# Ten slices of a projection product inside the index stage, and weight splits on GpSimd

**Profile.** One profiled execution on the slowest core, in us unless ns is written; L12 is line 12 of the kernel. 1 busy time (PEld: TensorE's weight loads), 2 busy tenths in 40 slices (PEclk: granted clock), 3 DMA queues, 4 the chain that ended last, 5 costly groups with the idle time before them and its releaser, 6 DMA issues.

```text
span 1640.6 us, 25912 instructions
## 1 busy us (share of the span) xinstructions
PE 1597.5 (97%) x11138; PEld 1536.2 (94%) x11138; DVE 923.1 (56%) x1295; ACT 632.7 (39%) x976; POOL 166.2 (10%) x269
## 2 busy tenths in 40 slices
PE   7899899899999999999999999999999999999998
PEld 7479757799999999999999999999999999999998
DVE  5478697446663466346657525546652566256643
ACT  6458636534331233123454442334321333133441
POOL 1000000021110011001112101121100111001200
PEclk9999999999999999999999999999999999999999
DMA  6101572121222222211322212321221222211221
GB/s 222 56 35 70 202 262 80 52 78 52 78 78 78 78 78 78 78 57 67 110 78 86 91 62 89 109 78 52 78 88 69 77 78 78 78 63 61 109 94 49
DMA packets 27427, 141.43 MB, mean 86 GB/s; under 512 B 3392, under 2 KB 7104, under 8 KB 14128
## 3 DMA queue, kind: packets, MB, share of 16 engines
q1 hardware_dynamic: 25520, 131.61, 22.7%
q10 hardware_dynamic: 1024, 5.35, 1.0%
q0 software_dynamic: 768, 2.81, 0.5%
HBM read 134.19 MB, written 5.43 MB: 85 GB/s over the span
## 4 chain that ended last, share of the span: by engine, by line
PE 92%; DVE 5%; ACT 2%; issue 1%; DMA 0%; SPq 0%; ACTq 0%; DVEq 0%
PE psum L662 73%; PE psum L713 9%; PE psum L753 2%; DVE score_p L1414 1%; DVE best L1408 1%; PE psum L611 1%; DVE stat L1290 1%; PE psum L702 1%; PE psum L566 1%; PE psum L531 1%; PE psum L829 0%; DMA xT<-in_xT 0%; PE psum L791 0%; PE psum L727 0%; PE psum L618 0%
## 5 line engine op out<-in xcount | busy, mean ns | idle before, releaser
L662 PE MATMUL psum<-a_hi,w_hi 128*128 128x320 f32 (+2 forms) x1440 | 331.0, 311 | 4.1 <-DVE a_lo L1342 2.2
L662 PE MATMUL psum<-a_lo,w_hi 128*128 128x320 f32 (+2 forms) x1440 | 329.5, 310 | 0.0
L662 PE MATMUL psum<-a_hi,w_lo 128*128 128x320 f32 (+2 forms) x1440 | 329.3, 310 | 0.0
L662 PE MATMUL psum<-g_hi,w_hi 128*128 128x320 f32 (+2 forms) x1312 | 299.5, 309 | 0.4
L662 PE MATMUL psum<-g_lo,w_hi 128*128 128x320 f32 (+2 forms) x1312 | 298.8, 309 | 0.0
L662 PE MATMUL psum<-g_hi,w_lo 128*128 128x320 f32 (+2 forms) x1312 | 298.7, 309 | 0.0
L1336 DVE TENSOR_TENSOR w_lo<-w_raw,w_hi 128x2048 fp32r<-128x2048 f32 (+1 forms) x101 | 227.2, 2249 | 119.5 <-ACT w_hi L1009 119.2
L662 PEld LDWEIGHTS psum<-a_hi,w_hi 128*128 128x128 f32 x1440 | 252.4, 189 | 5.5 <-issue 3.4
L1009 ACT ACTIVATE w_hi<-w_raw 128x2048 fp32r<-128x2048 f32 (+2 forms) x102 | 189.5, 1858 | 173.6 <-PE psum L662 171.8
L662 PEld LDWEIGHTS psum<-a_lo,w_hi 128*128 128x128 f32 x1440 | 252.6, 189 | 0.0
L662 PEld LDWEIGHTS psum<-a_hi,w_lo 128*128 128x128 f32 x1440 | 252.5, 189 | 0.0
(11 more groups left out here) (221 smaller groups left out, 1821.7 us busy)
## 6 DMA issues: line engine op xcount, KB each, us to landing
w_raw<-in_weights SPq DMA_DIRECT2D x93, 1024.0 KB, 4.8
key_b<-in_keyT SPq DMA_DIRECT2D x8, 1024.0 KB, 7.0
w_raw<-in_weights SPq DMA_DIRECT2D x8, 768.0 KB, 4.2
val_b<-in_val ACTq DMA_DIRECT2D x5, 1024.0 KB, 4.8
val_b<-in_val SPq DMA_DIRECT2D x3, 1024.0 KB, 11.6
xT<-in_xT SPq DMA_DIRECT2D x2, 1280.0 KB, 7.7
out_yT<-xT SPq DMA_DIRECT2D x8, 320.0 KB, 2.2
kidx_b<-in_kidxT SPq DMA_DIRECT2D x8, 256.0 KB, 4.1
```

Source lines behind the costliest of these rows:

```text
L662: last = pe.matmul(psum[:, 2 * j + bank, 0:t1 - t0], w[:, k, P * j:P * j + P], x[:, k, t0:t1], start=(k == 0 and n == 0), stop=(k == K - 1 ...
```

**Starting point.**

- time, median of 3 runs: 1641.79 us (1640.59 to 1642.63)
- span of the profiled execution: 1640.6 us
- PE busy: 1597.5 us (97%)
- PEld busy: 1536.2 us (94%)
- DVE busy: 923.1 us (56%)
- ACT busy: 632.7 us (39%)
- POOL busy: 166.2 us (10%)

**Task.**

```python
def attn_project(h, w_in, q_g, k_g, pos):
    z = h @ w_in                       # 1024 -> 1024 q, 256 k, 256 v, 512 qi, 64 ki, 8 wi
    ...
    q = partial_rope(rms_norm(q, q_g), pos)
    k = partial_rope(rms_norm(k, k_g), pos)
    qi = partial_rope(qi, pos)
    ki = partial_rope(ki, pos)[:, :, 0]
    return q, k, v, qi, ki, wi

def sparse_attend(q, qi, wi, q_pos, k, v, ki, k_sel):
    s = jnp.einsum('bqhd,bkd->bqhk', qi, ki) * (IDX_DIM ** -0.5)
    score = jnp.einsum('bqhk,bqh->bqk', jax.nn.relu(s), wi * (N_IDX_HEADS ** -0.5))
    ...
    _, idx = lax.top_k(score, k_sel)   # then softmax attention over the chosen keys
```

**Change tried.** TensorE makes the product of unit 3 (the first q unit) in ten slices of 12 matmuls, half a row tile's product each, at ten places in the index stage: four around the first four pairs of index matmuls, and six behind steps of the loop over samples. Its results lie in PSUM bank 0 for the first two tiles, and in bank 7 for the other three. ScalarE takes them out in three groups (take_q). The rounding of unit 4's weights and their lower part move into the index stage too. GpSimd makes the lower parts of units 5 to 8, which VectorE made before.

```diff
@@ -85,6 +85,10 @@
 QI, KI, Q, KU, V = (0, 2), 1, 3, 7, 8
 ZSTART = [ZQI, ZKI, ZQI + WU, ZQ, ZQ + WU, ZQ + 2 * WU, ZQ + 3 * WU, ZK, ZV]
 INDEX_AFTER = 2
+BESIDE = INDEX_AFTER + 1
+GROUPS = ((0, 1), (2, 3), (4,))
+GROUP_BANK = (0, 7, 7)
+SLICES = {(0, 0): (2, 0), (0, 2): (2, 1), (1, 0): (3, 0), (1, 2): (3, 1), (3, 0): (4, 0), (3, 2): (4, 1)}
 WKI = ZEND - ZKI
 WIDTH = [D if k == PC else WKI if (name, i) == ("qkv", KI) else WU for name, i, k in UNITS]
 OFFSET = [0]
@@ -238,9 +242,9 @@
         NU = len(UNITS)
         FIRST = {name: BASE[name] for name, _ in PH}
         LAST = {name: BASE[name] + len(ks) - 1 for name, ks in PH}
-        by_pool = [KI]
+        by_pool = [KI] + list(range(BESIDE + 2, V + 1))
         by_proj = [u for u, (name, _, k) in enumerate(UNITS) if k == PC]
-        products_of = [KC if u in by_proj else 2 for u in range(NU)]
+        products_of = [KC if u in by_proj else 3 if u == BESIDE else 2 for u in range(NU)]
         by_act = [u for u, (name, _, _) in enumerate(UNITS) if name in ("qkv", "gmlp_v")]
         by_dve = [u for u in range(NU) if u not in by_act and u not in by_proj]
         off_part = [sum(PARTS[:q]) for q in range(len(PARTS))]
@@ -253,7 +257,7 @@
         w_lo_ready, n_w_lo_ready = sem("w_lo_ready"), counts([u for u in range(NU) if u not in by_pool])
         w_lo_pool, n_w_lo_pool = sem("w_lo_pool"), counts(by_pool)
         product, n_product = sem("product"), counts([(u, j) for u in range(NU) for j in range(products_of[u])])
-        free_act, n_free_act = sem("free_act"), counts([(u, j) for u in by_act for j in range(2)])
+        free_act, n_free_act = sem("free_act"), counts([(u, j) for u in by_act for j in range(products_of[u])])
         free_dve, n_free_dve = sem("free_dve"), counts([(u, j) for u in by_dve for j in range(2)])
         op_keys = [(s, n) for s in OPERANDS for n in range(KC)]
         op_hi, n_op_hi = sem("op_hi"), counts(op_keys)
@@ -489,8 +493,9 @@
             sp.wait_ge(s_y, 16 * KC)
 
 
-        def index_pe(pe, turn):
-
+        def index_pe(pe, turn, part_q):
+
+            part_q(0, 0)
             pe.wait_ge(free_act, n_free_act[INDEX_AFTER, 1])
             pe.wait_ge(turned_out, n_turned_out[KI, 0])
 
@@ -536,7 +541,10 @@
                 if n == 1:
                     turn(INDEX_AFTER, 0)
                     turn(INDEX_AFTER, 1)
+                if n < 3:
+                    part_q((n + 1) // 2, (n + 1) % 2)
             pe.wait_ge(turned_out, n_turned_out[INDEX_AFTER, 1])
+            pe.wait_ge(free_act, n_free_act[BESIDE, 0])
             for m in range(NB // 2):
                 for c, (k0, w) in enumerate(chunks(KEYS)):
                     samples(m, c, k0, w)
@@ -544,6 +552,8 @@
                         sel(m - 1, c, k0, w)
                     if c:
                         head_pair(PAIRS_AHEAD + 2 * m + c - 1)
+                    if (m, c) in SLICES:
+                        part_q(*SLICES[m, c])
             for c, (k0, w) in enumerate(chunks(KEYS)):
                 sel(NB // 2 - 1, c, k0, w)
 
@@ -684,7 +694,7 @@
                     lower_part(pe, u)
                 for j, tiles in enumerate((range(4), (4,))):
                     free(u, j)
-                    if u == INDEX_AFTER + 1 and j:
+                    if u == BESIDE + 1 and j:
                         pe.wait_ge(relu_p_ready, len(n_relu_p_ready))
                     if ready and j == 0:
                         for k in range(KC):
@@ -715,6 +725,26 @@
                     last.then_inc(product, 1)
                     extra(u, j)
 
+            def part_q(t, half):
+
+                u = BESIDE
+                wh = w_hi(u)[:, :].rearrange("p (k c) -> p k c", k=KC)
+                wl = w_lo(u)[:, :].rearrange("p (k c) -> p k c", k=KC)
+                g = t // 2
+                if half == 0 and t == GROUPS[g][0]:
+                    if g == 0:
+                        lower_part(pe, u)
+                        free(u, 0)
+                    elif g > 1:
+                        pe.wait_ge(free_act, n_free_act[u, g - 1])
+                out = psum[:, GROUP_BANK[g], WU * (t % 2):WU * (t % 2) + WU]
+                for k in range(KC // 2 * half, KC // 2 * half + KC // 2):
+                    for n, (x, ww) in enumerate(((a_hi_0, wh), (a_hi_0, wl), (a_lo_0, wh))):
+                        last = pe.matmul(out, x[:, k, P * t:P * t + P], ww[:, k, :],
+                                         start=(k == 0 and n == 0), stop=(k == KC - 1 and n == 2), skip_group_check=True)
+                if half and t == GROUPS[g][-1]:
+                    last.then_inc(product, 1)
+
             def product_ki(u, hi, lo):
 
                 wh = w_hi(u)[:, 0:KC * WKI].rearrange("p (k c) -> p k c", k=KC)
@@ -836,10 +866,10 @@
             for i in range(9):
                 if i == KI:
                     product_ki(i, a_hi_0, a_lo_0)
-                else:
+                elif i != BESIDE:
                     product_a(i, a_hi_0, a_lo_0, operand("mix0") if i == 0 else None)
                 if i == INDEX_AFTER:
-                    index_pe(pe, turn)
+                    index_pe(pe, turn, part_q)
             attention_pe(pe)
             for i in range(4):
                 product_b(FIRST["attn_out"] + i, a_hi, a_lo, T // 2, operand("attn") if i == 0 else None)
@@ -864,7 +894,7 @@
                     product_b(FIRST[f"ple{l}"] + 1 + i, up_hi[l], up_lo[l], T // 2, operand(f"ple{l}") if i == 0 else None)
 
 
-        def index_act(act, turn_out, take_scores):
+        def index_act(act, turn_out, take_q, split_hi, take_scores):
 
             def relu_pair(i):
                 for n in (2 * i, 2 * i + 1):
@@ -880,6 +910,7 @@
                     turn_out(INDEX_AFTER, 0)
                     turn_out(INDEX_AFTER, 1)
                 relu_pair(i)
+            take_q(0)
             for m in range(NB // 2):
                 for c, (k0, w) in enumerate(chunks(KEYS)):
                     act.wait_ge(idx_s_ready, n_idx_s_ready[m, c, 0])
@@ -889,6 +920,11 @@
                                    scale=DI ** -0.5).then_inc(relu_s_act, 1)
                     if c:
                         relu_pair(PAIRS_AHEAD + 2 * m + c - 1)
+                    if (m, c) == (1, 1):
+                        split_hi(BESIDE + 1)
+                    if (m, c) == (2, 0):
+                        take_q(1)
+            take_q(2)
             take_scores()
 
         def take_scores_act(act):
@@ -1059,18 +1095,28 @@
 
             heads_summed = [0]
 
+            def take_q(g):
+
+                i = BESIDE
+                if g == 0:
+                    act.wait_ge(turned, n_turned[i - 2, 0])
+                    act.wait_ge(s_kiout, 32)
+                act.wait_ge(product, n_product[i, g])
+                for t in GROUPS[g]:
+                    last = act.activation(z[i % 2][:, t, :], psum[:, GROUP_BANK[g], WU * (t % 2):WU * (t % 2) + WU],
+                                          ACT.Copy, scale=rcol[:, 4, t:t + 1])
+                last.then_inc(free_act, 1)
+
             def project(i):
 
-                if 1 <= i < V:
+                if 1 <= i < V and i != BESIDE:
                     split_hi(i + 1)
                 if i == 0:
                     root_col("mix0")
                     act.wait_ge(col_inv, n_col_inv["mix0"])
                 dst = vtok if i == V else z[i % 2]
-                if 2 <= i < V:
-                    act.wait_ge(turned, n_turned[i - 2, 0 if i - 2 == KI else 1])
-                if i == KI + 2:
-                    act.wait_ge(s_kiout, 32)
+                if 2 <= i < V and i != BESIDE:
+                    act.wait_ge(turned, n_turned[i - 2, 1])
                 if i == KI:
                     act.wait_ge(product, n_product[i, 0])
                     act.activation(halves(z_ki[0:WKI, :]), psum[0:WKI, 0:2, 0:T // 2], ACT.Copy).then_inc(free_act, 1)
@@ -1082,7 +1128,10 @@
                     turn_out(i - 1, 0)
                     turn_out(i - 1, 1)
                     return
-                for j, tiles in enumerate((range(4), (4,))):
+                if i == BESIDE:
+                    act.wait_ge(free_act, n_free_act[i, 2])
+                    head_squares(i, range(TT))
+                for j, tiles in enumerate((range(4), (4,)) if i != BESIDE else ()):
                     act.wait_ge(product, n_product[i, j])
                     for t in tiles:
                         last = act.activation(dst[:, t, :],
@@ -1091,7 +1140,7 @@
                     last.then_inc(free_act, 1)
                     if i == KI + 1 and j == 0:
                         turn_out(KI, 0)
-                    if i not in (KI + 1, INDEX_AFTER + 1) and j == (i < V):
+                    if i != KI + 1 and j == (i < V):
                         turn_out(i - 1, 0)
                         turn_out(i - 1, 1)
                     if Q <= i < V:
@@ -1138,7 +1187,7 @@
             for i in range(9):
                 project(i)
                 if i == INDEX_AFTER:
```

(13 more changed lines are left out.)

**Predicted.** TensorE was taken to bound both the index stage and the stretch behind it. Stage growth of 11 us plus 15 us of waits minus the 14.5 us product gave +11.5 us, 1653 us, range 1645 to 1661.

**Effect.** Run time went up by 0.53%.

The changed kernel took 1651.08 us (median of 4 runs, 1650.20 to 1653.59) beside 1642.21 us for the kernel before, measured with it: ratio 1.0053, 95% interval 1.0038 to 1.0067, so 8.9 us slower. The forecast was 1653 us. The times of one kernel follow the clock that TensorE was granted: of 22 executions of the kernel before on one chip the four fastest (1639.2 to 1639.6 us) had 0.996 over the whole execution, the three slowest (1646.1 to 1648.5 us) 0.987 to 0.988.

The account below looks back on a forecast made before the run.

Parts of the forecast that it names:

- Little idle time to fill: Index stage: TensorE idles at most about 10 us, mostly in pieces shorter than a slice; the stage grows by 11 us.
- The wait at the turn of unit 3: Behind the index stage: VectorE must first search seven bits, z is done at about 20 us, TensorE waits 5 to 6.
- GpSimd's pass: Lower part of unit 5, behind the stage: GpSimd takes some 8.7 us for 2048 columns, against 2.29 on VectorE.
- The wait for unit 5's lower part: Behind the turn of unit 3: rounding ends near 20 us, GpSimd's lower part near 28.5; TensorE waits 7 us more.
- the later waits of 2 to 3 us: At a later unit: TensorE waits again by 2 to 3 us, as w_hi plus GpSimd's 8.7 us exceeds two units' 31.
- The sum behind the stage: Behind the index stage: TensorE's waits add up to 15 us and eat the whole 14.5 us product taken out.

**Why the prediction was right, and where its sizes were off.**

The change made the kernel 8.9 us slower (1642.21 to 1651.08 us); 11.5 us slower had been forecast, with this argument. The main cause, in the profiles: putting 14.4 us of one query unit's product into the index stage made the stage 14.1 us longer (40.8 to 55.0 us), and taking it out behind the stage gave only 3.9 us back (92.6 to 88.7 us), because there TensorE now waits for VectorE and for GpSimd's lower part.

**Little idle time to fill: right, the size too small.** The forecast put the stage's growth at 11 us, on the ground that TensorE's 10 us of gaps are mostly shorter than a slice of 1.45 us and that taking out, rounding and subtracting in the stage add waits. Measured were 14.1. They divide so, with the other kernels' profiles: the last six slices cost 6.1 us of their 8.7 (put behind the stage, it went from 47.9 to 41.8 us); the first four cost 1.0 us of their 5.8 (within what the clock moves: the stage before took 40.8 us in one profile and 42.9 in another); and 7.0 us were neither: 1.5 us of waiting because the take-out and the first sample step share a PSUM bank, 2.4 us behind the subtraction that was put into VectorE's queue in mid-stage, and about 3 us of matmuls at TensorE's lower clock. The last of these the forecast did not have. The waits were shown by moving the two: with the take-out ahead of ScalarE's last relus before that step the wait was gone from the profile (1.73 to 0.21 us) and the kernel took 1650.04 us, which the noise doesn't tell from 1651.08; with rounding and subtraction moved it took 1648.36 us. A run with one matmul instead of twelve in each slice still took 1651.30 us, with a stage of 51.8 us at a granted clock of 0.80 (0.94 with all matmuls); with those two moves added it took 1641.34 us with 44.1. So about half of the growth was waits and slow clock, not the product's own matmuls.

**The wait at the turn of unit 3: right.** Seven bits of VectorE's search stand ahead of unit 3's reciprocal; the forecast let z be ready about 20 us behind the stage and TensorE wait 5 to 6 us. Measured were 19.8 and 5.3. Not in the forecast: the turn itself, behind that wait, ran at the lower clock and took 2.39 instead of 1.09 us.

**GpSimd's pass: wrong in size.** It was put at 8.7 us by scaling a row of 576 columns in 2.45 us. It took 4.5 to 4.6. That row ran while VectorE had two-input passes of its own (three that take 0.8 us each took 3.71 together beside it), so it may have held a stall; this was not tested. "GPSIMD Engine Reference" in the Trainium skill gives, under "Elementwise — side-by-side cycle accounting", 4497 ns for an elementwise add of two tensors over 2048 fp32 columns, and the trace agrees for this subtraction. The wait for unit 5's lower part was therefore 2.2 us (129.7 to 131.9) instead of 7, and would have been 3.5 behind a turn at the full clock; the later waits of 2 to 3 us didn't come.

**The sum behind the stage.** Forecast: 15 us of waits against 14.5 us saved. Measured: 14.4 - 3.9 = 10.5 us lost, by rows 5.3 + 2.2 us of waits, 1.3 us for the slow turn and 1.7 us because the next product ran partly at the lower clock (16.11 instead of 14.39 us). So the waits were half of what was forecast, and 3.0 us of slow clock that had no term in the forecast stood in for part of them. The stretch was 4 us better than forecast and the stage 3 us worse, and that the two errors nearly cancelled in the total was luck.

**Why the wait could not simply be removed.** The forecast derived the wait at the turn from the seven bits ahead of it. With three bits there the kernel took 1647.56 us: that wait was gone, and others for GpSimd's lower parts came at later units (5.5 us in three). With the bits spread as two, five, five, five and six and both repairs in the stage it took 1644.41 us, and the chain behind the stage ran through ScalarE and VectorE and not through TensorE for 82.6 us. VectorE's search of 31 bits at 1.72 us, 53 us, can only start when the stage's last matmul is done, so whatever lengthens the stage delays it by the full amount, while TensorE's product taken from behind frees an engine that then waits for VectorE. No kernel got from the stage's end to attention in under 86.4 us, though TensorE's work there was down to 77.5 us.

**GpSimd as a help to VectorE.** It isn't one here. Each of its passes holds a 128x1 instruction of VectorE for 3.1 to 3.3 instead of 0.16 us, more than the 2.29 us of work that it takes over. Added to the kernel before, where TensorE bounds, the passes cost nothing measurable (1642.35 against 1641.32 us). With the parts back on VectorE the stretch behind the stage was shorter in all three profiles (88.7 to 86.7 us in the changed kernel, 89.0 to 86.4 with ten slices and the repairs, 88.0 to 87.2 with four slices); of the times only the last pair is clear of the noise (1637.70 against 1636.08 us), and the changed kernel's shows nothing (1651.08 against 1651.35 us). How much of it is the stalls and how much the lower part that is ready 2.3 us sooner was not separated.

**What of the idea holds.** Four slices in the real gaps at the stage's start, the take-out and the splits in idle time, the other six slices directly behind the stage while VectorE starts its search, six bits ahead of unit 3's reciprocal, and no GpSimd pass for units 5 to 8: 1636.08 us, 0.9956 of the kernel before (0.9941 to 0.9971). The stage is then 41.8 us and the stretch behind it 87.2 us.

**Open.** What puts TensorE at the lower clock in the stage in one execution and not in another: the same wait of 1.73 us was followed by a slice of 2.41 us in the changed kernel's profile and of 1.62 or 1.63 us in three others. And why the attention stretch takes 126 or 128 us.

**What to carry to other kernels.**

Before moving work of a saturated engine into a gap, look for the serial work of another engine that starts when the gap's stage ends: every microsecond by which the stage grows delays it, and what is taken out behind is only worth the slack of that other engine. Count gaps one by one against the size of a slice and put slices, take-outs and side jobs where each queue is idle; here four slices of ten cost about 1 us and the other six 6.1. After such a move the order of the dependent engine's work has to be laid anew: with four slices inside, one line that spread the search bits differently was worth 9 us (1646.85 to 1637.70). And be wary of scaling a short row for the price of a moved operation: 2.45 us for 576 columns, read while other passes ran beside it, gave 8.7 us for a pass that took 4.5.

**What the runs showed of the hardware that had not been expected.**

- With a GpSimd pass over two SBUF operands in flight (4.6 us), VectorE's next instruction with two SBUF inputs waited to its end, even one of 128x1 (3.05 to 3.31 instead of 0.16 us, in all 40 passes of the ten profiles that have them), while an instruction over one tensor in SBUF that began inside such a pass kept its 1.29 us.
- GpSimd's subtraction over 128x2048 fp32 took 4.52 to 4.64 us, VectorE's 2.29.
- Work taken off TensorE came back as a lower clock: 100 matmuls fewer in the stage, the granted clock there 0.80 instead of 0.94, steps of 2.1 instead of 1.13 us, and no time gained in the kernel (1651.30 against 1651.08 us).
